# Hybrid SSM, convolution and pooling trunk: SSM rows before phase tables in layer 0, and another place and time for the in-chunk matrices

### Which function is being tuned?

```python
for l in range(2):
    z = rms_norm(x, norm1) @ w_in            # u_a 512, v_b 1024, u_c 512, gates 3*1024
    # SSM: 32 groups of 16 channels, complex state of 64 per group
    h = scan(abar * h + bbar @ u_a)          # along the sequence
    y = Re(c @ h) + d * u_a
    g = gelu(y)
    y_a = (g * sigmoid(g @ w_glu + b_glu)) @ ssm_w_proj
    # convolution: GLU, causal depthwise of 31 taps, layer norm, silu
    y_b = silu(layer_norm(dwconv(glu(v_b)))) @ conv_w_proj
    # pooling: causal means over 2, 4, 8, 16 positions, minus the input
    y_c = (group_matmul(pool(u_c)) * scale) @ pool_w_proj
    x = x + (gate0 * y_a + gate1 * y_b + gate2 * y_c) @ w_out
    h = rms_norm(x, norm2)
    x = x + (silu(h @ w_gate) * (h @ w_up)) @ w_down
return rms_norm(x, final_norm)
```

### What was edited?

In layer 0 the phase-table copies stand behind the last block of SSM rows in the queue, and are four transfers where there were eight; for that the two halves of layer 0's PHS tiles change places. The fetch of KM stands earlier in both layers and waits for the first norm's last block, for the last input matrices and for the store of KM, no longer for `st1`. KM and WPR lie where the second convolution output (CV1) and the last four gate tiles were, and these lie where WPR was; there the convolution's second block waits for two staging tiles to be read out.

```diff
--- before.py
+++ after.py
@@ -180,8 +180,6 @@
                 yield whats
                 if i == 8 and pt < 3:
                     put("st1", l, pt + 1)
-                    if pt == 2:
-                        put("km_in", l)
                     state["sums"] = pt + 2
                 if i > 3:
                     step(state["rots"])
@@ -238,12 +236,12 @@
             step(ra)
             step(g0, 2)
             drain(ra)
-            want_tabs(l)
             step(g0, 2)
             ub = block("u", l, 3)
             step(ub, 2)
             step(g0, 2)
             drain(ub)
+            want_tabs(l)
             step(g0, 2)
             put("uc_pad", l)
             sc = None
@@ -270,6 +268,8 @@
                     for what in hc:
                         put(*what)
                     hc.clear()
+                if k == 9:
+                    put("km_in", l)
             for whats in blocks("p", l, (2, 3)):
                 for what in whats:
                     put(*what)
@@ -515,7 +516,7 @@
     UC = at("uc", [16, 2, 258], BF16, o_rd)
     PO = at("po", [4, NB, 512], BF16, o_rd)
     ACTB = at("actb", [NB, 8, 512], BF16, o_ra)
-    CV = [at("cv%d" % i, [4, 512], F32, o) for i, o in enumerate((o_rb, o_rb + 8192, o_x, o_x + 8192))]
+    CV = [at("cv%d" % i, [4, 512], F32, o) for i, o in enumerate((o_rb, o_x + 32768, o_x, o_x + 8192))]
     WC = at("wc", [16, 2, 9, 16], BF16, o_rc)
     W1 = at("w1", [16, 2, 128], BF16, o_rc + 9216)
     ZT = at("zt", [8, 128], BF16, o_rc)
@@ -527,8 +528,8 @@
     GR = at("gr", [32, 256], BF16, o_x)
     TAB = [at("tab%d" % i, [2, 4, 256], F32, o_x + 16384 + 8192 * i) for i in range(2)]
     YB = at("yb", [4, 2048], BF16, o_x + 16384)
-    KM = at("km", [8, 4, 128], BF16, o_rc + 9216)
-    WPR = at("wpr", [4, 1024], BF16, o_x + 32768)
+    KM = at("km", [8, 4, 128], BF16, o_rb + 8192)
+    WPR = at("wpr", [4, 1024], BF16, o_rb + 8192)
     TG = [at("tg%d" % i, [512], F32, o_x + 40960 + 2048 * i) for i in range(3)]
     LT = [at("lt0", [2, 512], F32, o_x + 40960), at("lt1", [2, 512], F32, o_x + 47104)]
     WGRF = at("wgrf", [4, 128], F32, o_x + 45056)
@@ -540,7 +541,7 @@
     EDGE = at("edge", [4, 4, 2, 2], F32, o_x + 63488 + 1792)
     assert NPT * 64 <= 1792
     ACC = [at("acc%d" % i, [3, 512], F32, o_x + 8192 * i) for i in range(2)]
-    GT = [at("gt%d" % i, [512], F32, o_rb + 2048 * i) for i in range(8)]
+    GT = [at("gt%d" % i, [512], F32, (o_x + 24576 if i > 3 else o_rb) + 2048 * i) for i in range(8)]
 
     ACCE = [at("acce%d" % i, [3, 512], F32, o_rc + 8192 * i) for i in range(2)]
 
@@ -655,7 +656,7 @@
             sl = slice(2 * (hq % 2), 2 * (hq % 2) + 2)
             return TAB[hq // 2 % 2][:, 1, sl], TAB[hq // 2 % 2][:, 0, sl]
         n = hq % 3 if l else hq
-        return PHS[l][n][:, 0], PHS[l][n][:, 1]
+        return PHS[l][n][:, 1 - l], PHS[l][n][:, l]
 
     css = [l * LC + 64 for l in range(NL)]
     are, aim, ldt = ([COLS[:, css[l] + 16 * i:css[l] + 16 * i + 16] for l in range(NL)] for i in range(3))
@@ -734,9 +735,8 @@
                 e.wait_ge(V.sem, V.at("apply", 0, 1))
                 e.wait_ge(A.sem, A.at("turn_s", l, 2 * pt + 1))
                 for i in range(2):
-                    for k in range(2):
-                        to = TAB[pt][:, k, 2 * i:2 * i + 2]
-                        e.dma_start(out=to, in_=PHS[0][2 * pt + i][:, 1 - k]).then_inc(t.sem, t.tick(l, pt))
+                    to = TAB[pt][:, :, 2 * i:2 * i + 2]
+                    e.dma_start(out=to, in_=PHS[0][2 * pt + i][:, :]).then_inc(t.sem, t.tick(l, pt))
                 return
             if pt > 1:
                 e.wait_ge(V.sem, V.at("scan", l, pt - 2, 11))
@@ -760,7 +760,8 @@
 
         def km_in(l):
             t = ds("km")
-            e.wait_ge(P.sem, P.at("st1", l, 3))
+            e.wait_ge(V.sem, V.at("apply", 2 * l, 3))
+            e.wait_ge(P.sem, P.at("in_mats", l, 3, 1))
             e.wait_ge(ds("k_out").sem, ds("k_out").at(l))
             e.dma_start(out=KM[:, :], in_=s_k[:, :]).then_inc(t.sem, t.tick(l))
 
@@ -1342,6 +1343,9 @@
             if m == 0:
                 if b == 0:
                     e.wait_ge(ds("k_out").sem, ds("k_out").at(l))
+                if b == 1:
+                    e.wait_ge(ds("stg2").sem, ds("stg2").at("c", l, 2))
+                    e.wait_ge(ds("stg3").sem, ds("stg3").at("p", l, 3))
                 for pt in (2 * b - 4, 2 * b - 3):
                     if b > 1:
                         e.wait_ge(ds("g_out%d" % pt).sem, ds("g_out%d" % pt).at(l))
```

### What did one profiled run look like?

The page is one execution under the profiler, slowest core; times in us unless marked ns, Lnnn a source line. Parts: engine busy times, 40 slices in busy tenths (PEclk is TensorE's granted clock), DMA queues, the critical chain, the costliest instruction groups (busy, mean ns, idle before and its releaser), DMA issues.

```text
span 2051.9 us, 29007 instructions; the slowest of 8 cores (2044.4 to 2051.9 us)
## 1 busy us (share of the span) xinstructions
PE 1946.4 (95%) x10372; PEld 893.2 (44%) x10544; DVE 988.8 (48%) x1437; ACT 630.2 (31%) x1040; POOL 84.9 (4%) x166
## 2 busy tenths in 40 slices
PE   4699999999999999999999979999999999999996
PEld 1245444444444444444444434444444444444443
DVE  6779664444545444422444876444446223233235
ACT  6424762222332103121332258222224110101123
POOL 1001000000000000000000000000000000000000
PEclk9899999999999999999999989999999999999998
DMA  9638741221441133242384864212242220413104
GB/s 234 138 70 158 142 99 21 42 42 21 143 73 31 31 52 74 52 83 33 102 196 92 166 145 82 73 21 42 42 144 42 42 42 7 66 31 52 31 11 164
DMA packets 80171, 160.52 MB, mean 78 GB/s; under 512 B 17696, under 2 KB 50848, under 8 KB 77216
## 3 DMA queue, kind: packets, MB, share of 16 engines
q0 software_dynamic: 22352, 80.19, 23.5%
q1 hardware_dynamic: 55120, 77.41, 12.7%
q10 hardware_dynamic: 2560, 1.05, 0.3%
HBM read 195.68 MB, written 27.39 MB: 109 GB/s over the span
## 4 chain that ended last, share of the span: by engine, by line
PE 89%; ACT 3%; DVE 2%; issue 2%; SPq 2%; DMA 1%; ACTq 1%; DVEq 0%
PE ps L911 85%; PE ps L1068 2%; SPq L697 1%; PE ps L1048 1%; DMA km<-k_mid 1%; ACTq L1297 1%; DVE tmp L1433 1%; ACT sq L1268 1%; DVE tmp L1657 0%; PE ps L1015 0%; PE ps L1019 0%; DMA ud<-stg 0%; PE ps L995 0%; SPq L710 0%; SPq L739 0%
## 5 line engine op out<-in xcount | busy, mean ns | idle before, releaser
L911 PE MATMUL ps<-h,slot 128*128 128x512 bf16 x5255 | 1194.0, 380 | 18.5 <-DVE h L1436 6.9
L911 PEld LDWEIGHTS ps<-h,slot 128*128 128x128 bf16 x5376 | 525.8, 98 | 649.3 <-issue 23.8
L1433 DVE TENSOR_TENSOR actb<-ps,sgf 128x512 bf16<-128x512 f32 x176 | 121.5, 691 | 416.6 <-PE ps L911 396.6
L911 PE MATMUL ps<-actb,slot 128*128 128x512 bf16 x1379 | 304.2, 379 | 1.5
L1415 ACT ACTIVATE sgf<-ps 128x512 f32<-128x512 f32 x176 | 105.0, 597 | 630.3 <-PE ps L911 623.8
L1436 DVE SCALAR_TENSOR_TENSOR acc<-gt,ps 128x512 f32<-128x512 f32 x180 | 123.4, 687 | 238.2 <-PE ps L911 236.4
L1408 ACT ACTIVATE gt<-ps,hb 128x512 f32<-128x512 f32 x192 | 131.0, 687 | 332.8 <-PE ps L911 332.7
L911 PEld LDWEIGHTS ps<-actb,slot 128*128 128x128 bf16 x1408 | 137.8, 98 | 166.1
L1433 DVE TENSOR_TENSOR x<-ps,x 128x512 f32<-128x512 f32 x192 | 130.2, 689 | 134.1 <-PE ps L911 134.1
L854 POOL DMA_DIRECT2D slot<-wts x144 | 76.0, 530 | 1757.8 <-PE ps L911 1589.8
L1268 ACT ACTIVATE sq<-x 128x512 bf16<-128x512 f32 x160 | 94.5, 624 | 116.1 <-DVE x L1436 60.4
(11 more groups left out here) (137 smaller groups left out, 1004.9 us busy)
## 6 DMA issues: line engine op xcount, KB each, us to landing
slot<-wts POOLq DMA_DIRECT2D x150, 512.0 KB, 6.2
x<-xT SPq DMA_DIRECT2D x16, 512.0 KB, 17.1
x<-xT SPq DMA_DIRECT2D x4, 2048.0 KB, 16.4
x_mid<-x SPq DMA_DIRECT2D x4, 2048.0 KB, 8.5
x<-x_mid SPq DMA_DIRECT2D x4, 2048.0 KB, 17.2
outT<-x SPq DMA_DIRECT2D x4, 2048.0 KB, 6.7
uc<-stg SPq DMA_DIRECT2D x64, 64.0 KB, 6.3
hc<-stg SPq DMA_DIRECT2D x32, 128.0 KB, 2.8
```

The lines of the kernel that those rows point to most:

```text
L911: ins = e.matmul(out, lhsT=a, rhs=b, start=k == 0, stop=k == len(pairs) - 1)
L1433: return e.tensor_tensor(out=out, in0=a, in1=b, op=op)
```

### What were the times without the change?

| | before |
|---|---|
| time, median of 3 | 2056.85 us |
| profiled execution, its own time | 2053.78 us |
| its span, slowest core | 2051.9 us |
| TensorE matmul busy | 1946.4 us (95%) |
| VectorE busy | 988.8 us (48%) |
| ScalarE busy | 630.2 us (31%) |
| chain that ended last | TensorE 89%, ScalarE 3%, VectorE 2%, issue 2%, SyncE's queue 2%, DMA 1% |
| DMA km<-k_mid in that chain | 1% |

### What happened to the run time?

About level: a run takes 0.22% less time than it did.

| | before | changed |
|---|---|---|
| time, median of 22 runs each | 2053.14 us | 2049.28 us |
| ratio, 95% interval | 1 | 0.9978 (0.9972 to 0.9985) |
| profiled execution, span of the slowest core | 2051.9 us | 2047.4 us |

By the ratio the kernel is 0.22% faster, 4.5 us at 2053.14 us; the two medians lie 3.9 us apart. The forecast was 13.4 us less, three times what the ratio gives. That 2049.28 us still lies between the forecast's 2036 and 2053 is luck: about half of the way down from its base of 2056.85 us, a median of three runs, is the kernel before itself, which came out at 2053.14 us over 22.

The account below looks back on a forecast made before the run. The prediction took TensorE, busy 95% of the span, as the bound, with only gaps in its stream to win: 2056.85 - 3.5 (layer 0) - 10 (layer 1) = 2043.5 us, range 2036 to 2053.

Parts of the forecast that it names:

- SSM rows earlier are worth about 5 us in layer 0: Layer 0: last SSM rows, queued ahead of the tables, start some 5.6 us earlier; about 5 us is kept.
- the first scan step: Layer 0: it needs the tables, now issued behind the rows, and its vector work gates a TensorE wait soon after.
- The new wait on the pool rows takes back about 1.5 us: Layer 0, convolution's second block: pool rows issued until perhaps 191 land in 6 to 10 us; first eviction comes at 191.5.
- landings over 13 us: Slower case, both layers: pool rows land this late, evictions stall, banks stay taken, TensorE waits and cools; about 2062 us.
- Removing the wait for KM in layer 1 is worth 10 us: Layer 1 after the convolution: load placed some 85 us earlier ends TensorE's 9.54 us idle; net 10 us.
- The slow-clock matmuls: Layer 1, after the KM wait: groups at 1.01 to 1.03 us instead of 0.61; about 2 us of this goes.

### Why was the prediction right in its mechanisms and wrong in two sizes?

Two terms of the forecast were mis-sized, and each accounts for about half of the miss: the new wait that the change brings, put at 1.5 us, and the wait for KM that it removes, put at 10 us. The main cause of the small gain is the first: the second convolution output was put on a staging tile from which pool rows are still being copied, so in layer 0 ScalarE holds four evictions until the rows have landed, TensorE waits for their banks, and the lead of 4.8 us that the row order had won is given back (medians of the eight cores). With that output elsewhere and the wait gone, everything else as changed, the kernel took 2043.92 us, ratio 0.9947 (0.9933 to 0.9961), against 0.9978 (0.9972 to 0.9985) for the change as it was made.

The terms, as medians over the eight cores of one profiled execution of each kernel, minus the same stretch of the kernel before. "Without the stall" is the changed kernel with that output elsewhere; "tables alone" has only the rows ahead of the tables in four transfers; "places alone" has only the earlier KM load and the new places:

| stretch | forecast | changed | without the stall | tables alone | places alone |
|---|---|---|---|---|---|
| layer 0 up to the convolution | -5 | -4.8 | -5.1 | -5.5 | +0.6 |
| layer 0, output groups to last pooling matmuls | +1.5 | +4.1 | -1.5 | 0.0 | +4.3 |
| layer 1, convolution to pool-weight fold | -10 | -5.1 | -5.0 | +0.9 | -5.0 |

- "SSM rows earlier are worth about 5 us in layer 0" was right. TensorE's wait for them fell from 12.8 to 3.1 us on core 4 and its next matmuls came 9.5 us earlier; by the convolution 4.85 us of that was left. About 1 us went at once in the wait of the matmuls that build KM for their operand from VectorE (L977, 1.6 us against 0.5); the larger loss on this core is three waits for VectorE's staging writes (3.4 us). VectorE itself waits 4.7 us there for convolution rows, issued at 137.26 instead of 141.26, only 4 us earlier, because the first pool rows and the store of KM stand in the queue behind the tables. On five other cores the first of these waits is the larger loss: 2.1 to 3.6 us, where the kernel before had none. The forecast also allowed for the first scan step, whose tables now come behind the rows: VectorE waited at most 0.8 us for them. That VectorE and this queue are the causes was read from the traces and not tried.
- "The new wait on the pool rows takes back about 1.5 us" named the right wait and mis-sized it: +4.1 us in the changed kernel, +4.3 with the new places alone, where the rows came no earlier. The step that failed is the account of the landing and of what it holds up. The forecast had the rows land 6 to 10 us after issue, which fits core 4 of the kernel before, and set that against the first eviction; that the four banks stay taken and TensorE waits, it kept for landings over 13 us. In the kernel before, the slowest pool row of layer 0 already took 9.8 to 14.9 us on the eight cores (10.1 on core 4); in the changed kernel it took 10.8 to 13.4 us on seven of them, and TensorE waited 3.2 to 7.9 us. On core 6, where it took 7.7 us, TensorE waited 1.25 us and reached the last pooling matmuls 6.7 us earlier than before. ScalarE works in order: behind the held eviction stand three more (2.42 us for the four), a table load (1.28 us) and the first four SSM outputs (2.07 us), and TensorE needs the banks of the evictions for its second output group and those of the outputs for its third. On core 4 the landing at 200.25 puts the last of these at 206.05. In the Trainium skill, "PSUM — Partial Sum Buffer", section "Engine vs sequencer instructions", ScalarE's queue is a strict first in, first out; the trace agrees: outputs whose matmuls were through before 200 are evicted only from 203.98.
- The clock made it dearer. After the wait of 3.92 us the profile shows a granted clock of 0.51 from 203 to 209 us, near the 1.2 GHz level, where it was 1.00 from 190 to 199, and what takes 0.61 us took 1.01 to 1.04. The six sets of matmuls that begin with the wait's end took 5.7 us (203.35 to 209.04), six such sets in the kernel before 3.3 us (202.45 to 205.71).
- "Removing the wait for KM in layer 1 is worth 10 us" was right on the core it was read from and wrong for the kernel. Core 4 won 9.8 us in that stretch. But before the change the wait was 6.3, 2.2, 8.4, 3.7, 9.5, 6.0, 5.6 and 3.2 us on cores 0 to 7, and the gains were 5.5, 0.1, 8.5, 3.6, 9.8, 5.1, 5.0 and 2.3 us, most cores about their own wait, core 1 next to nothing. The row of core 1 before:

```profile
PE ps L1015 <- DMA km<-k_mid: 2.2, 1, 2.2
```

  The page shows the slowest core, and that was the one with the longest wait; with the tables alone core 4's was 5.6 us and the longest, 8.9 us, was core 5's, then the slowest core. The step that failed is to take this one core's wait for the kernel's; the median of the eight, 5.8 us, is near what came. The slow-clock matmuls gave back little, since a wait of 1.5 to 2.1 us for the scan came up on every core, and on seven of them matmuls of 1.01 us followed it again.
- The sum. The stretches, -4.8, +4.1 and -5.1, make -5.8 us, against 4.5 us less by the ratio (3.1 to 5.7 by its interval). The ratios price the same three terms in the time of the kernel, at 2053.14 us: the row order alone 0.997, 6.2 us won; with the KM load and the places, but without the stall, 0.9947, another 4.7 us won; with the stall 0.9978, 6.4 us lost. Their intervals leave 2 to 3.5 us on each. So the forecast's 5 us for the row order was about right, its 10 us for KM about twice and its 1.5 us for the new wait about a quarter of what was measured. The places alone agree: 4.7 us won and 6.4 lost would make the kernel 1.7 us slower, and their 1.0008 (0.9996 to 1.002) is 1.6 us.

### What carries over to other kernels?

A tile that is moved to let one transfer start early takes the waits of its new place with it: size that wait by all that its engine does in order behind it, and by the banks that this holds, not by the first instruction alone. Read a DMA wait on every core before it enters a sum for a kernel whose slowest core counts: the page shows the unluckiest. A lead won early in a layer is worth only what the next wait lets through, so follow it stage by stage.

### What did the runs show of the hardware?

The same load of KM in layer 1 took 12.2 to 18.2 us from issue to landing on the eight cores of the kernel before, where it was issued at 1170.3 to 1174.7 right behind 16 transfers of pool rows, and 5.0 to 8.7 us in the changed kernel, issued ahead of them at 1076.3 to 1089.0. What made the difference was not tried.

ScalarE's change of function table took 1.28 us, and in the changed kernel's layer 0 it stood between the held evictions and the first SSM outputs. The Trainium skill, "ScalarE activation tables: per-element evaluation and per-set limits", section "What a function is on this engine", gives 1283 ns for it, and the trace agrees.
